# The last four adaLN terms made inside the attention for 18 distinct rows, and the sample part finished one supertile before the attention ends

**Profiler page.** One profiled execution on the slowest core, in us unless ns is written; L12 is line 12 of the kernel. 1 busy time (PEld: TensorE's weight loads), 2 busy tenths in 40 slices (PEclk: granted clock), 3 DMA queues, 4 the chain that ended last, 5 costly groups with the idle time before them and its releaser, 6 DMA issues.

```text
span 3626.1 us, 74207 instructions; the slowest of 8 cores (3591.9 to 3626.1 us)
## 1 busy us (share of the span) xinstructions
PE 2974.9 (82%) x24684; PEld 1744.3 (48%) x24952; DVE 1974.8 (54%) x3493; ACT 1361.0 (38%) x2042; POOL 493.6 (14%) x436
## 2 busy tenths in 40 slices
PE   0478787787867878888888888886999999999997
PEld 0245555555544555555555555533444444444444
DVE  0235565555657666656766666543355455455444
ACT  0134444444434554544455454422232232232221
POOL 2011111111111111110011010022211211211200
PEclk9789898898988899999999999987999999999998
DMA  9657777678779797755535343348243343343343
GB/s 160 149 112 158 143 128 143 129 143 143 148 126 194 107 125 115 120 89 125 114 71 113 70 103 72 75 119 202 99 152 111 128 151 109 119 152 109 120 152 133
DMA packets 164431, 456.15 MB, mean 126 GB/s; under 512 B 25570, under 2 KB 77026, under 8 KB 146786
## 3 DMA queue, kind: packets, MB, share of 16 engines
q0 software_dynamic: 71808, 195.45, 34.3%
q1 hardware_dynamic: 92260, 255.94, 22.7%
HBM read 579.63 MB, written 78.67 MB: 182 GB/s over the span
## 4 chain that ended last, share of the span: by engine, by line
PE 58%; DVE 12%; issue 11%; DMA 10%; ACT 6%; another core or an unknown queue 1%; DVEq 1%; POOL 0%; ACTq 0%; SPq 0%; POOLq 0%
PE ps_pair L448 27%; PE ps_pair L788 8%; PE ps_pair L646 6%; DMA sb_Xb<-pool,sb_ptT 5%; PE ps_pair L680 3%; PE ps_pair L544 2%; PE ps_pair L568 2%; DVE sb_smx L1394 2%; PE ps_one L705 2%; PE ps_one L584 1%; ACT sb_PTb L1001 1%; PE ps_pair L684 1%; PE ps_one L694 1%; DVE sb_aT L1149 1%; DVE sb_R L1539 1%
## 5 line engine op out<-in xcount | busy, mean ns | idle before, releaser
L448 PE MATMUL ps_pair<-sb_h2Tb,sb_w_fs 128*128 128x512 bf16 (+1 forms) x2949 | 628.1, 371 | 40.9 <-DMA sb_w_fs<-w_d 20.3
L1687 POOL DMA_INDIRECT sb_Xb<-pool,sb_ptT x256 | 244.4, 955 | 1810.0 <-PE ps_pair L544 482.2
L448 PEld LDWEIGHTS ps_pair<-sb_h2Tb,sb_w_fs 128*128 128x128 bf16 x3008 | 286.8, 99 | 379.4 <-issue 60.4
L646 PE MATMUL ps_pair<-sb_ident,sb_Xb 128*128 128x128 bf16 x4096 | 292.5, 236 | 120.9 <-DMA sb_Xb<-pool,sb_ptT 71.2
L1312 DVE TENSOR_REDUCE sb_mx<-ps_pair 128x1 f32<-128x512 f32 (+2 forms) x576 | 329.9, 616 | 91.5 <-PE ps_pair L544 63.9
L1027 ACT ACTIVATE sb_Ps<-ps_pair,sb_sm_n 128x1024 bf16<-128x1024 f32 (+1 forms) x136 | 145.4, 1069 | 569.7 <-DVE sb_sm_n L1396 387.5
L788 PE MATMUL ps_pair<-sb_w_f,sb_aT 128*128 128x512 bf16 x1421 | 323.6, 385 | 20.2 <-DVE sb_aT L1149 18.5
L1001 ACT ACTIVATE sb_PTb<-ps_pair 128x1024 bf16<-128x1024 f32 x320 | 286.5, 898 | 138.9 <-PE ps_pair L568 79.1
L646 PEld LDWEIGHTS ps_pair<-sb_ident,sb_Xb 128*128 128x128 bf16 x4096 | 269.1, 107 | 140.4 <-issue 136.3
L1149 DVE TENSOR_TENSOR sb_aT<-sb_SIL,ps_pair 128x512 bf16<-128x512 f32 (+1 forms) x198 | 126.8, 643 | 365.2 <-ACT sb_SIL L1119 352.8
L1039 ACT COPY sb_XT<-ps_pair 128x1024 bf16<-128x1024 bf16 x256 | 250.2, 1015 | 171.9 <-PE ps_pair L646 163.1
(11 more groups left out here) (215 smaller groups left out, 4273.4 us busy)
## 6 DMA issues: line engine op xcount, KB each, us to landing
sb_w_fs<-w_d SPq DMA_DIRECT2D x94, 1024.0 KB, 5.9
sb_xr<-xpT SPq DMA_DIRECT2D x64, 256.0 KB
sb_R<-xp SPq DMA_DIRECT2D x32, 512.0 KB, 4.7
yp<-sb_R SPq DMA_DIRECT2D x32, 512.0 KB, 4.9
sb_wada<-w_ada POOLq DMA_DIRECT2D x24, 512.0 KB, 28.6
w_d<-w_ff POOLq DMA_DIRECT2D x22, 512.0 KB, 13.3
hT_d<-sb_hT SPq DMA_DIRECT2D x8, 1024.0 KB, 16.5
sb_hT<-hT_d SPq DMA_DIRECT2D x8, 1024.0 KB, 6.9
```

Of the source, the lines that this page charges most:

```text
L448: m = h.matmul(o, lhs(kc), rhs(kc), start=kc == 0, stop=kc == KC - 1)
L646: m = h.transpose(o[:, j * 128:(j + 1) * 128], X[:, j * KVL + kc * 128:j * KVL + (kc + 1) * 128], ident[:])
L1687: h.indirect_dma_start(out=Xb[m % NXB][:, :], out_offset=None, in_=pool_d[g][:, :], in_offset=bass.IndirectOffsetOnAxis(ap=ptT[0:NPG, 2 * ...
```

**Timings so far.**

- three runs: 3628.17, 3875.57 and 3894.13 us
- profiled execution: 3629.11 us; span of its slowest core 3626.1 us
- TensorE matmul busy: 2974.9 us (82% of the span)
- VectorE busy: 1974.8 us (54%)
- ScalarE busy: 1361.0 us (38%)
- GpSimd busy: 493.6 us (14%)
- chain that ended last: TensorE 58%, VectorE 12%, issue 11%, DMA 10%

**Task.**

```python
def ada_terms(c, w_ada, b_ada):
    a = jax.nn.silu(c) @ w_ada + b_ada
    return jnp.split(a[:, None, :], 6, axis=-1)      # sh1, sc1, g1, sh2, sc2, g2
...
h = x * (1 + ada[1]) + ada[0]
q, c_kv, k_rope, u, b_g, g_a, g_c = mixer_in(h, ...)              # one projection, w_in
o = prompt_attention(...)      # causal, 2048 keys; the sample part reads 16384 past keys through a page table
y_a = o @ w_oa;  y_c = (b_g * short_conv(u)) @ w_oc
mix = (sigmoid(g_a) * y_a + sigmoid(g_c) * y_c) @ w_o
x = layer_norm(ALPHA * x + g1 * mix)
h2 = x * (1 + sc2) + sh2
f = (silu(h2 @ w_ff1) * (h2 @ w_ff3)) @ w_ff2
x = layer_norm(ALPHA * x + g2 * f)
```

**Patch.** The four terms are made for the 18 distinct vectors (`gate_rows`), each 1024 columns wide, at blocks 20, 28, 44 and 52 of the attention's 320, with their weights loaded by GpSimd from the first page after the projections on. They are stored as 2 + 16x8 rows and read back with a broadcast. The merge weights and FFN casts come after them. The sample's thirds are spread over the attention without its last 16 blocks (`N_REST`), and `sample_out` stands at `K_OUT`, two blocks into the last supertile. From there on the loads of mT, of three tiles of x, of the first FFN weights (`w_fs`, moved in SBUF) and of w_o are issued. The w_f2 loads each wait for a column group of the first FFN up product. The buffers of cb2 have a semaphore of their own.

```diff
+    wq = [sb(f"wq{i}", [128, 8, D], BF16) for i in range(2)]; badat = sb("badat", [NV, 4 * D])
...
+    def weave(steps, third, h0, h1, n_yield, n_rest=0):
...
-            while k < h0 + (h1 - h0) * y // n_yield:
+            while k < h0 + (h1 - h0) * min(y, n_yield) // n_yield:
...
+    N_REST = len(blks) - step0[NS - 1]
+    K_OUT = step0[NS - 1] + 2
+
+    ADA_AT = {20: 0, 28: 1, 44: 2, 52: 3}
...
-        a, k0, k1 = MERGES[i - 1], step0[i] + 4, step0[i + 1]
+        a, k0, k1 = MERGES[i - 1], step0[i] + (20 if i == 1 else 4), step0[i + 1]
...
+        def gate_rows(i):
+            h.wait_ge(wq_ld[i % 2], 16 * 8 * (i // 2 + 1))
+            o = open2("at", i)
+            for c in range(2):
+                m = mm(o[0:NV, c * 512:(c + 1) * 512], lambda kc: cTs[:, kc, :], lambda kc: wq[i % 2][:, kc, c * 512:(c + 1) * 512], 8)
+            filled(m)
...
+                    if k in ADA_AT:
+                        gate_rows(ADA_AT[k])
...
+                if k == K_OUT:
+                    sample_out()
...
-        h.wait_ge(c_exp, 3)
-        for half in range(2):
-            h.wait_ge(wada_ld, 16 * 8 * (half + 2))
-            for v in range(3):
-                for c in range(2):
-                    o = open2("at", half, v, c)
-                    for s in range(2):
-                        c0 = c * D + s * 512
-                        m = mm(o[:, s * 512:(s + 1) * 512], lambda kc: cTexp[:, v, kc, :], lambda kc: wada[:, kc, c0:c0 + 512], 8)
-                    filled(m)
...
-        weave(attention(), third, H_PROJ, N_THIRD, Y_ATT)
+        weave(attention(), third, H_PROJ, N_THIRD, Y_ATT - N_REST, N_REST)
...
-            if mc == 0:
-                sample_out()
...
+        def gate_rows(i):
+            h.wait_ge(*full("at", i))
+            if i == 0:
+                h.wait_ge(bada_ld, 16)
+            else:
+                h.wait_ge(ada_st, 32 * i)
+            after()
+            src, b = dbl("at", i)[0:NV], badat[:, i * D:(i + 1) * D]
+            if i == 2:
+                out(h.scalar_tensor_tensor(out=adst[:], in0=src, scalar=1.0, in1=b, op0=ALU.add, op1=ALU.add), "at", i)
+            else:
+                out(add(adst[:], src, b), "at", i)
...
-        for half in range(2):
-            h.wait_ge(*(full("at", 0, 2, 1) if half else full("af")))
-            for kc in range(8):
-                h.dma_start(out=wada[:, kc, :], in_=wd["w_ada"][kc * 128:(kc + 1) * 128, (half + 1) * 2 * D:(half + 2) * 2 * D]).then_inc(wada_ld, 16)
-        h.wait_ge(*full("at", 1, 2, 1))
-        h.wait_ge(cvo_st, 16)
-        h.memset(Vst[:, :, :, VH:VH + 1], 1.0).then_inc(v_ones, 1)
-        h.wait_ge(v_ones, 1)
+        h.wait_ge(*full("af"))
...
+            j = n - n_first
+            if j == 0:
+                h.wait_ge(*freed("qb", NS, TS - 1))
+                h.wait_ge(*freed("b", NS, 3))
+                h.wait_ge(cb_st, 16 * (NS + 1))
+                h.wait_ge(k_st, 16 * 9 * NS)
+                h.wait_ge(v_st, 16 * NS)
+                h.wait_ge(q_st, 16 * NS)
+                h.wait_ge(cvo_st, 16 * (PB + 1))
+            if j in (0, 1, 5, 7):
+                i = (0, 1, 5, 7).index(j)
+                if i >= 2:
+                    h.wait_ge(*full("at", i - 2))
+                for kc in range(8):
+                    h.dma_start(out=wq[i % 2][:, kc, :], in_=wd["w_ada"][kc * 128:(kc + 1) * 128, (2 + i) * D:(3 + i) * D]).then_inc(wq_ld[i % 2], 16)
+            elif j >= 12 and weights:
+                if j == 12:
+                    h.wait_ge(*freed("at", 3))
+                for _ in range(4):
+                    weight_load()
+            elif j >= 12 and casts:
                 cast()
+            if 2 * n == NXB:
+                h.wait_ge(cvo_st, 16)
+                h.memset(Vst[:, :, :, VH:VH + 1], 1.0).then_inc(v_ones, 1)
             for a in range(2):
                 m = 2 * n + a
...
-        h.wait_ge(o_rdy, NS * NH)
-        h.wait_ge(*full("oT", order[-1]))
...
+                    h.wait_ge(*full("ff", 0, k))
                     h.dma_start(out=w_f2[:, 2 * k:2 * k + 2, :], in_=wd["w_ff2"].rearrange("(k p) n -> p k n", p=128)[:, 2 * k:2 * k + 2, :]).then_inc(f2_ld, 16)
...
+        def ada_store(i):
+            h.wait_ge(*freed("at", i))
+            h.dma_start(out=adap_d[:, i * D:(i + 1) * D], in_=adst[0:PB, :]).then_inc(ada_st, 16)
+            h.dma_start(out=adas_d[:, :, i * D:(i + 1) * D], in_=adst[PB:NV, :].unsqueeze(1).to_broadcast([SB, T, D])).then_inc(ada_st, 16)
...
+            if k - 2 in ADA_AT:
+                ada_store(ADA_AT[k - 2])
...
+            if k == K_OUT + 3:
+                h.wait_ge(*freed("of"))
+                h.dma_start(out=oT_d, in_=oTs[:]).then_inc(oT_st, 16)
+                out_load(0)
+                h.wait_ge(oT_st, 16)
+                h.wait_ge(w13_st, 16 * 2 * NFG)
+                for g in range(NWR):
+                    w_load(0, g)
+                for n in range(NRA):
+                    row_load(n)
```

More of the change, by code:

```diff
@@ L88, in build @@
     cbT_d = dtmp("cbT_d", [NS + 1, 128, 4, SW], BF16)
-    w13_d = dtmp("w13_d", [NFG, 128, 2, 8, 256], BF16); ada_d = dtmp("ada_d", [3, 128, 4 * D], F32)
+    w13_d = dtmp("w13_d", [NFG, 128, 2, 8, 256], BF16); adap_d = dtmp("adap_d", [PB, 4 * D], F32); adas_d = dtmp("adas_d", [SB, T, 4 * D], F32)
     base = (nc.sbuf_base + 191) // 64 * 64
@@ L115, in build @@
     sm_c = [sb(f"sm_c{i}", [128, 1]) for i in range(2)]; sm_s = [sb(f"sm_s{i}", [128, 1]) for i in range(2)]
-    sm_l = sb("sm_l", [128, 1]); sm_r = sb("sm_r", [128, 1])
+    sm_l = sb("sm_l", [128, 1]); sm_r = sb("sm_r", [128, 1]); cTs = sb("cTs", [128, 8, NV], BF16)
     b_begin = mark["at"]
@@ L153, in build @@
     mark["at"] = c_end
-    wada = sb("wada", [128, 8, 2 * D], BF16); cTf = sb("cTf", [128, 8, NV]); cTs = sb("cTs", [128, 8, NV], BF16); cTexp = sb("cTexp", [128, 3, 8, 128], BF16)
+    wada = sb("wada", [128, 8, 2 * D], BF16); cTf = sb("cTf", [128, 8, NV])
     assert mark["at"] <= c_end + NXB * TOK * LAT * 2 + 8192 + 1024 + 4096
@@ L174, in build @@
     p_end = mark["at"]
[L175 to L178, removed]
     mark["at"] = vs_begin
@@ L193, in build @@
     w_g = sb("w_g", [128, 8, 2 * D], BF16); w_oa = sb("w_oa", [128, 4, D], BF16); w_oc = sb("w_oc", [128, 4, D], BF16)
+    tg_begin = mark["at"]
     TG = sb("TG", [128, 2, SW])
+    mark["at"] = att_end
+    wq = [sb(f"wq{i}", [128, 8, D], BF16) for i in range(2)]; badat = sb("badat", [NV, 4 * D])
+    assert mark["at"] <= tg_begin
+    mark["at"] = tg_begin
+    adst = sb("adst", [NV, D])
     mark["at"] = c_end
@@ L198, in build @@
     mT = sb("mT", [128, 8, SW], BF16)
+    w_fs = [sb(f"w_fs{i}", [128, 2, 8, 256], BF16) for i in range(NWR)]
     r_begin = mark["at"]
-    R = [sb(f"R{i}", [128, D]) for i in range(NR)]; ptmp = sb("ptmp", [128, D])
-    assert mark["at"] <= kv_begin - 1024
+    NRA = (kv_begin - 1024 - r_begin) // (4 * D)
+    R = [sb(f"R{i}", [128, D]) for i in range(NRA)]
+    assert NRA >= 3 and mark["at"] <= kv_begin - 1024
     mark["at"] = kv_begin
@@ L207, in build @@
     g1bc = sb("g1bc", [128, D]); g_begin = mark["at"]; G2 = sb("G2", [128, D]); B2 = sb("B2", [128, D]); ln1 = sb("ln1", [128, 2, D])
-    h2Tb = sb("h2Tb", [128, 8, SW], BF16); w_fs = [sb(f"w_fs{i}", [128, 2, 8, 256], BF16) for i in range(NWR)]; SIL = [sb(f"SIL{i}", [128, SW]) for i in range(2)]
+    h2Tb = sb("h2Tb", [128, 8, SW], BF16); R += [sb(f"R{i}", [128, D]) for i in range(NRA, NR)]; ptmp = sb("ptmp", [128, D]); SIL = [sb(f"SIL{i}", [128, SW]) for i in range(2)]
     assert mark["at"] <= att_end - 8192
@@ L262, in freed @@
         return bank_out[bank_of[k]], freed_at[k]
-    const_ld, c_ld, w1_ld, wada_ld, bada_ld = (sem(n) for n in ("const_ld", "c_ld", "w1_ld", "wada_ld", "bada_ld"))
-    ada_st = [sem("ada_st0"), sem("ada_st1")]; c_silu = sem("c_silu"); c_exp = sem("c_exp"); adaf_rdy = sem("adaf_rdy")
+    const_ld, c_ld, w1_ld, wada_ld, bada_ld = (sem(n) for n in ("const_ld", "c_ld", "w1_ld", "wada_ld", "bada_ld")); wq_ld = [sem("wq_ld0"), sem("wq_ld1")]
+    ada_st = sem("ada_st"); c_silu = sem("c_silu"); adaf_rdy = sem("adaf_rdy")
     x_ld = [sem(f"x_ld{i}") for i in range(NXR)]
@@ L278, in build @@
     wg_ld, wk_ld, v_ones, wo_ld, ln1_ld, ada_ld = (sem(n) for n in ("wg_ld", "wk_ld", "v_ones", "wo_ld", "ln1_ld", "ada_ld"))
-    hc_ld, oT_ld, mT_st, mT_ld = sem("hc_ld"), sem("oT_ld"), [sem("mT_st0"), sem("mT_st1")], sem("mT_ld")
+    hc_ld, cc_ld, oT_ld, mT_st, mT_ld = sem("hc_ld"), sem("cc_ld"), sem("oT_ld"), [sem("mT_st0"), sem("mT_st1")], sem("mT_ld")
     m_rdy, mv_rdy, lsd_rdy, nmr_rdy, xh_rdy = (sem(n) for n in ("m_rdy", "mv_rdy", "lsd_rdy", "nmr_rdy", "xh_rdy"))
@@ L360, in build @@
     Y_ATT = 6 + len(blks)
-    def weave(steps, third, h0, h1, n_yield):
+    def weave(steps, third, h0, h1, n_yield, n_rest=0):
         y, k = 0, h0
@@ L365, in weave @@
             y += 1
-            while k < h0 + (h1 - h0) * y // n_yield:
```

(105 more changed lines are left out.)

**Forecast.** TensorE was taken to wait, at both ends of the attention, for transfers and work in line ahead of it. From 3628 us: less 90 and 40, plus 15, 10 and 5, gives 3528 us, range 3485 to 3570.

**After the run.** Change in run time: -0.37%.

The changed kernel takes 3613.31 us, the kernel before 3628.4 us (medians of 12 runs each); the ratio is 0.9963 with a 95% interval of 0.9949 to 0.9977. The profiled execution took 3612.08 us; the span of its slowest core is 3610.5 us.

The account below looks back on a forecast made before the run.

Parts of the forecast that it names:

- A gain of 90 us at the start: Before the attention: taking the 103 us block of adaLN work away, less 12 us for x loads, gains 90 us.
- 15 us of TensorE for the 64 matmuls: In the attention: the rows, as 64 matmuls in place of 192, cost 15 us, nearly all on the path.
- 10 us for late gathers: In the attention: 8 MB of adaLN weight loads, moved where transfer engines are nine tenths busy, cost 10 us.
- 40 us at the end of the attention: Late end: sample output 14 blocks earlier lets w_o and first FFN weight loads start under other work; gain 40 us.
- The early end of the sample: Last 16 blocks of the attention: they lose the sample's work as a filler, at a cost of 5 us.
- The strongest way to the other side: In the attention: 8 MB more loads delay gathers; six or seven 18 us waits eat the gain; 3640 us; no own chance.

Follow-up runs that it names:

- the adaLN part alone: The whole change without the sample's early end: sample work over the whole attention, its output in the last merge, loads behind it back in place; 3583.56 us, ratio 0.9895.

**Why the prediction was wrong.**

The forecast was 3528 us in a range of 3485 to 3570; measured were 3613.31 us. In the profiles the kernel gained 15.6 us where 100 were forecast. Of the 84.4 us that are missing, 50.6 are in the attention's first supertile (of 512 rows; 75.6 us longer, where 15 + 10 had been added), 30.9 in supertiles 2 to 7, for which the sum had no term, and 13.9 behind them (21.1 us gained, where 40 less 5 had been set); the start gave 11.0 more than forecast. The main cause is the first: gathers of pages that come late because GpSimd holds them back and then lets them go behind a burst of weight loads.

**A gain of 90 us at the start, when the adaLN rows leave the place between the sample's projection and the first supertile: right.** The first gathered pages are turned at 128.76 us in place of 225.57 us, and the attention starts 101.0 us earlier (976.0 against 1077.1 us).

**15 us of TensorE for the 64 matmuls: right.** Sixteen of them take 3.61 us in the trace, all 64 about 14.4 us.

**10 us for late gathers: this is the step that failed, and the main cause of the outcome.** In the first supertile of the attention TensorE's waits for gathers rise from 6.8 to 56.8 us. The forecast had priced only the bytes that the transfer engines get to move. It had not walked through GpSimd's program, which issues weight loads and gathers in one order: GpSimd stops three times, 65.4 us in all (for a part of that time it would have waited for free page buffers), for TensorE and VectorE to be through with the adaLN rows, which they reach 17 to 29 us after it does, and every gather behind it stops too. With these matmuls at blocks 16, 24, 40 and 46 in place of 20, 28, 44 and 52, and no byte less, GpSimd's stops fell to 14.3 us, the waits for gathers to 30.5 us, and the kernel took 3580.49 us, a ratio of 0.9887 in place of 0.9963: 27 us from four numbers. With seven eighths of the adaLN weights left out as well, it took 3576.63 us; so with most of the holds away the bytes are worth 9.5 us of the first supertile and about 4 us of time, within the uncertainty. With the holds kept, leaving out these bytes gave 3576.43 and 3583.47 us. To take out either gave nearly all the time that taking out both gave: hold and bytes do their harm together, when eight loads are let go late and the gathers come behind them. By the waits they part a little: the first wait, 14.75 us, is of the bytes alone: it comes ahead of the holds, stays when they go (13.64 us) and goes with the bytes. A last 17 to 20 us of waits stand at the merge weights, now four loads ahead of a page pair's gathers, where the kernel before had two; no run changed that count, so this cause is argued and not shown. The Trainium skill, in "DMA: Bandwidth & Descriptors", section "Issuing engines are not separate DMA queues", says that transfers from any engine run on the same 16 DMA engines and interleave; the trace agrees so far as a small store of SyncE took 23.46 us beside GpSimd's and SyncE's large loads.

**40 us at the end of the attention: half of it came, and it had been paid for.** The stage from the last merges to the FFN's second column group fell by 17.1 us (119.7 to 102.6). Three things were wrong.
- The two pieces of the chain, 22.41 us for w_o and 33.64 us for the FFN weights, were taken as time to be won. TensorE itself waited 8.4 and 20.3 us for the two, 28.7 us together, so these waits alone could not give 40.
- One of its two waits, 33.64 us of the chain, was read as the wait for the first FFN weights, which the change loads early. It is for the fourth group, whose load is issued only after the second column group of the FFN, right where that piece of the chain begins. It is still there at 29.42 us on the slowest core, where TensorE's wait for it went only from 20.3 to 16.0 us; on the others it went from 17.6 to 22.3 us down to 5.6 to 15.7 us, and the FFN's median over the eight cores fell by 11.4 us (1137.3 to 1125.9). Mostly it was the w_f2 loads that slowed it, and issuing one per column group from the first on did not spread them enough: with four groups more of delay, and the adaLN matmuls at the earlier blocks in both kernels, TensorE's wait for it fell from 14.5 to 4.2 us.
- The early end of the sample was priced at 5 us. It puts the sample's 76 units of work into 310 steps and not 326, and supertiles 2 to 7 took 23.5 us more than in the kernel with the adaLN part alone (993.2 against 969.7 us). The last supertile, freed of that work, should have given it back. It took 80.3 us, against 82.1 before: the x tiles and FFN weights now issued there stand ahead of mT's first store, and VectorE waits 10.08 us for that buffer. Without these loads, and with the adaLN matmuls at the earlier blocks, the last supertile took 67.9 us, but the whole kernel was no faster (ratio 0.9889 against 0.9887).

The denser sample work also shifts the blocks at which GpSimd comes to its waits. With the adaLN part alone, at the same blocks, GpSimd's stops were 36.2 us, the waits for gathers 27.8 us, and the kernel took 3583.56 us, a ratio of 0.9895. So the early end as built costs 0.7%. With the earlier blocks it costs nothing that can be told from zero (0.9887), so nearly all of the loss goes with the holds.

The strongest way to the other side was named: late gathers, each a stop of the in-order TensorE. It had priced six or seven waits of 18 us for a kernel at 3640 us; six came, with a sum of 56.8 us, of 4 to 20 us each. The mechanism was named and the chance and the term in the sum were too small.

What stays open: how many of the 27 us are the two small waits and how many the hold ahead of the merge weights (about 10 and 15 us by the waits), and whether the merge weights at two a page pair with the earlier rows would bring the last 17 to 20 us; that was not tried.

**What to carry to other kernels.**

Work moved from a place where it stops everything to a place "under" other work brings its waits with it. Before pricing its bytes, list the waits that it adds to each in-order program and what stands behind each of them: here waits of GpSimd of 17 to 29 us held back gathers for which TensorE then stood. A schedule given in fixed step numbers has to be set anew when another part of the change alters how fast the other work passes those steps.

**What was not expected of the hardware.**

- Leaving out seven eighths of the adaLN weights, or ending most of the holds, each bring about 30 us in the first supertile (292.2 and 296.1 us against 322.6), and both together only 36 us (286.6 us).
- The transfer engines were less busy in the stage where the gathers came late (0.80 against 0.90), and yet full (0.97 to 1.07) in the two parts of it that hold 46.4 of the 56.8 us of waits. In the kernel before they were as full for 100 us (1.01 to 1.05), with two loads ahead of a page pair and not eight or four, and the gather waits of the whole stage were at most 6.8 us. The share of busy time does not tell what stands ahead of the one transfer that is wanted.
- The first small store (128 KB) behind 4.5 MB of SyncE's loads in the last supertile, with eight w_o loads of GpSimd just issued, took 23.46 us in the chain, from its issue to the VectorE instruction that it released.
